# Row loads ahead of the weight stream, row normalisation around the first splits, and c apart from the other vectors

**Trace summary.** How to read it: one execution, slowest core, us unless ns; L and a number is a source line. 1 busy time by engine, 2 the same in 40 slices (tenths; PEclk the granted TensorE clock), 3 DMA queues, 4 the chain that set the end, 5 groups by cost and what they waited for, 6 DMA issues and landing times.

```text
span 2171.9 us, 30870 instructions
## 1 busy us (share of the span) xinstructions
PE 2075.9 (96%) x12230; PEld 1818.6 (84%) x12230; DVE 1371.8 (63%) x1766; ACT 1089.0 (50%) x1453; POOL 52.5 (2%) x60
## 2 busy tenths in 40 slices
PE   5999999999999998999998999999899999999996
PEld 3678888878889987999997888888798889998885
DVE  4764665557776656566765566666764755775555
ACT  6632455544444444434456666666454344774432
POOL 0000000000000000000000000010000000000001
PEclk9999999999999999999999899999999999999998
DMA  8963543338885565454464455555554456335552
GB/s 301 372 210 97 186 163 100 122 129 276 280 289 181 203 205 153 151 179 166 163 209 166 151 185 185 182 180 203 171 174 163 134 189 185 108 114 174 194 194 78
DMA packets 204990, 394.56 MB, mean 182 GB/s; under 512 B 6846, under 2 KB 26036, under 8 KB 202580
## 3 DMA queue, kind: packets, MB, share of 16 engines
q1 hardware_dynamic: 201312, 376.07, 51.5%
q0 software_dynamic: 2304, 15.30, 1.8%
q10 hardware_dynamic: 1268, 1.70, 0.3%
HBM read 390.88 MB, written 2.16 MB: 181 GB/s over the span
## 4 chain that ended last, share of the span: by engine, by line
PE 89%; DVE 6%; ACT 2%; issue 1%; DMA 1%; ACTq 0%; DVEq 0%; SPq 0%
PE ps L2055 13%; PE ps L2057 12%; PE ps L2056 12%; PE ps L2075 9%; PE ps L2067 8%; PE ps L2069 8%; PE ps L2068 8%; PE ps L2076 5%; DVE w_lo L1152 1%; PE ps L2155 1%; PE ps L2319 1%; PE ps L2297 1%; PE ps L2146 1%; ACT w_hi L503 1%; PE ps L2147 1%
## 5 line engine op out<-in xcount | busy, mean ns | idle before, releaser
L1152 DVE TENSOR_TENSOR w_lo<-raw,w_hi 128x1024 fp32r<-128x1024 f32 (+1 forms) x660 | 795.1, 1221 | 605.9 <-ACT w_hi L503 604.3
L503 ACT ACTIVATE w_hi<-raw 128x1024 fp32r<-128x1024 f32 (+1 forms) x660 | 684.1, 1051 | 673.1 <-PE ps L2057 348.6
L2067 PE MATMUL ps<-act,w_hi 128*128 128x256 f32 x1152 | 332.5, 289 | 4.2 <-DVE w_lo L1152 3.2
L2069 PE MATMUL ps<-act,w_lo 128*128 128x256 f32 x1152 | 325.9, 283 | 0.0
L2068 PE MATMUL ps<-act,w_hi 128*128 128x256 f32 x1152 | 325.8, 283 | 0.0
L2075 PE MATMUL ps<-act,w_hi 128*128 128x512 f32 x896 | 316.0, 398 | 4.7 <-DVE w_lo L1152 3.4
L2055 PE MATMUL ps<-w_hi,act 128*128 128x512 f32 (+1 forms) x640 | 252.5, 395 | 4.3 <-DVE w_lo L1152 4.3
L2076 PE MATMUL ps<-act,w_lo 128*128 128x256 f32 x896 | 250.9, 280 | 0.0
L2057 PE MATMUL ps<-w_hi,act 128*128 128x512 f32 (+1 forms) x640 | 248.0, 388 | 0.0
L2056 PE MATMUL ps<-w_lo,act 128*128 128x512 f32 (+1 forms) x640 | 247.6, 387 | 0.0
L2055 PE MATMUL ps<-w_hi,gated 128*128 128x512 f32 x576 | 227.0, 394 | 2.3 <-DVE gated L1902 1.4
(11 more groups left out here) (299 smaller groups left out, 2803.9 us busy)
## 6 DMA issues: line engine op xcount, KB each, us to landing
raw<-in_ssd_w_in SPq DMA_DIRECT2D x80, 1024.0 KB, 5.1
raw<-in_w_in SPq DMA_DIRECT2D x72, 1024.0 KB, 5.2
raw<-in_w_ada SPq DMA_DIRECT2D x48, 1024.0 KB, 6.4
raw<-in_dsa_w_in SPq DMA_DIRECT2D x36, 1024.0 KB, 5.0
raw<-in_ssd_w_out SPq DMA_DIRECT2D x32, 1024.0 KB, 5.0
raw<-in_dsa_w_out SPq DMA_DIRECT2D x32, 1024.0 KB, 5.1
raw<-in_w_out SPq DMA_DIRECT2D x16, 1024.0 KB, 5.1
raw<-in_w_proj_a SPq DMA_DIRECT2D x12, 1024.0 KB, 5.1
```

The source lines that it names most:

```text
L503: e.activation(w_hi[:, nth(u) % SPLIT, :, :w], raw[:, t % RAW, 2 * h:2 * h + 2, :w], ACT.Copy).then_inc(hi_done, 1)
L1152: e.tensor_tensor(w_lo[:, slot, :, :w], raw[:, t % RAW, 2 * h:2 * h + 2, :w], w_hi[:, slot, :, :w].bitcast(F32), ALU.subtract).then_inc(lo ...
L2067: e.matmul(o, wh, hi, start=first and f % 2 == 0, stop=False, skip_group_check=True)
L2069: ins = e.matmul(o, wl, hi, start=False, stop=last and f % 2 == 1, skip_group_check=True)
```

**Timings so far.**

| | before |
|---|---|
| time, median of three runs | 2174.11 us (2171.52 to 2177.59) |
| profiled execution, time / span | 2173.57 us / 2171.9 us |
| TensorE busy | 2075.9 us (96%) |
| VectorE busy | 1371.8 us (63%) |
| ScalarE busy | 1089.0 us (50%) |
| mean granted TensorE clock | 0.984 |
| first 40 us: TensorE busy, 0 to 20 / 20 to 40 us | 0.89 / 13.89 us |
| 20 to 40 us: ScalarE busy, DMA share | 19.72 us, 0.68 |

**Computes.**

```python
silu_c, silu_cc = silu(c), silu(c_ctx)
shift, scale, gate = split(silu_c @ w_ada + b_ada, 3)        # w_ada: 2048 x 6144
shift_c, scale_c, gate_c = split(silu_cc @ w_ada + b_ada, 3)
h  = rmsnorm(x,   norm_g) * (1 + scale)   + shift            # x:   256 x 2048
hc = rmsnorm(ctx, norm_g) * (1 + scale_c) + shift_c          # ctx: 256 x 2048
p  = h @ w_in                # and the keys and values of hc; then attention, gates,
...                          # a state-space block and a latent-attention block
```

**Modification.** The loads of x and the context are issued before the first weight tile instead of after two. ScalarE squares the rows and takes the root before the first split, and scales the row blocks between the first splits. c and c_ctx have a tile of their own (`t1`), loaded first on ScalarE's queue with the identity matrix, and are turned alone; the other eleven loads go out from the Pool queue, and TensorE turns those vectors behind the first unsplit tile.

```diff
             for n in range(FIRST["gate_a"]):
-                if n == 2:
+                if n == 0:
                     for t in range(TT):
                         sp.dma_start(x[:, t, :], a["x"][t * P:(t + 1) * P, :]).then_inc(S["rows_in"], 16)
...
@@ scalar @@
-            small(tables[:, 0:P], a["tables"][:, 0:P])
...
+            e.dma_start(t1[0:16, 0:128], row(a["c"])).then_inc(S["tables_in"], 16)
+            e.dma_start(t1[16:32, 0:128], row(a["c_ctx"])).then_inc(S["tables_in"], 16)
+            e.dma_start(tables[:, 0:P], a["tables"][:, 0:P]).then_inc(S["tables_in"], 16)
...
-            splits(0, 4)
...
             square(2)
             square(3)
-            nth_splits(4, 2)
             root(sm[:, 40:44], sm[:, 36:40], S["row_mean"], 1, S["row_root"])
+            nth_splits(0, 2)
             e.wait_ge(S["row_rstd"], 1)
             e.wait_ge(S["squares1"], 4)
             normalise(0)
-            nth_splits(6, 2)
             normalise(1)
-            nth_splits(8, 4)
+            nth_splits(2, 2)
             normalise(2)
+            normalise(3)
+            nth_splits(4, 6)
             h_copy(0)
-            normalise(3)
+            nth_splits(10, 2)
             nth_splits(12, 4)
...
@@ vector @@
             e.wait_ge(S["vec_turned"], 1)
-            e.tensor_copy(vec[:, :], ps[:, 4, 0:V_W]).then_inc(S["vec_ready"], 1)
+            e.tensor_copy(vec[:, V_C:V_C + 32], ps[:, 6, 0:32]).then_inc(S["vec_ready"], 1)
...
-            splits(0, 4)
...
-            nth_splits(4, 2)
             e.wait_ge(S["row_root"], 1)
             e.reciprocal(sm[:, 44:48], sm[:, 40:44]).then_inc(S["row_rstd"], 1)
-            nth_splits(6, 2)
+            nth_splits(0, 8)
             ada_rows(0)
             nth_splits(8, 8)
             ada_rows(1)
+            e.wait_ge(S["vec_turned"], 2)
+            e.tensor_copy(vec[:, 0:V_C], ps[:, 6, 0:V_C]).then_inc(S["vec_ready"], 1)
             nth_splits(16, 2)
+            e.wait_ge(S["vec_ready"], 2)
             modulate(0)
...
@@ gpsimd @@
+            small(t0[0:48, 0:128], row(a["b_ada"]))
...
+            small(tables[0:4, T_SEL:T_SEL + 2], a["tables"][0:4, T_SEL:T_SEL + 2])
@@ tensor @@
-            e.wait_ge(S["small_loaded"], 16 * 14)
...
+            e.wait_ge(S["tables_in"], 16 * 3)
+            e.transpose(ps[:, 6, 0:32], t1[0:32, 0:P], ident[0:32, 0:32]).then_inc(S["vec_turned"], 1)
+
+            def turn_vectors():
+
+                e.wait_ge(S["small_loaded"], 16 * 11)
...
             modulation(0, 0, 6)
             modulation_rest(0)
+            turn_vectors()
             modulation(1, 0, 2)
             turn_xn(0)
             turn_xn(1)
```

More of the change, by code:

```diff
@@ L526, in sqrt_table @@
                 fixed()
-                e.wait_ge(S["tables_in"], 64)
+                e.wait_ge(S["tables_in"], 16 * 7)
                 e.activation(sm[:, 43:44], tables[:, T_TRI + P:T_TRI + P + 1], ACT.Sqrt)
@@ L536, in _ @@
             n = 0
-            def small(dst, src):
-                e.dma_start(dst, src).then_inc(S["small_loaded"], 16)
-            small(tables[:, 0:P], a["tables"][:, 0:P])
             row = lambda v: v.rearrange("(c p) -> c p", p=P)
[L541 to L553, removed]
+            e.dma_start(t1[0:16, 0:128], row(a["c"])).then_inc(S["tables_in"], 16)
+            e.dma_start(t1[16:32, 0:128], row(a["c_ctx"])).then_inc(S["tables_in"], 16)
+            e.dma_start(tables[:, 0:P], a["tables"][:, 0:P]).then_inc(S["tables_in"], 16)
             cols = gated[:, 1, 16:24, :].rearrange("p a b -> p (a b)").rearrange("p (k m) -> p k m", m=P)
@@ L1966, in fixed, with small @@
             def fixed():
-                e.wait_ge(S["small_loaded"], 16 * 14)
+                e.wait_ge(S["small_loaded"], 16 * 11)
             def bc(dst, src, done):
                 e.dma_start(dst, src.partition_broadcast(P)).then_inc(done, 16)
+            def small(dst, src):
+                e.dma_start(dst, src).then_inc(S["small_loaded"], 16)
+            row = lambda v: v.rearrange("(c p) -> c p", p=P)
+            small(t0[0:48, 0:128], row(a["b_ada"]))
+            small(t0[48:64, 0:128], row(a["norm_g"]))
+            small(t0[64:96, 0:128], row(a["ssd_norm_g_2"]))
+            small(t0[96:100, 0:128], row(a["dsa_q_norm_g_2"]))
+            small(t0[100:102, 0:128], row(a["dsa_kv_norm_g_2"]))
+            small(t0[0:48, 128:256], row(a["ssd_conv_b_2"]))
+            small(t0[48:96, 128:256], row(a["ssd_conv_w_2"][0, :]))
+            small(t0[0:48, 256:384], row(a["ssd_conv_w_2"][1, :]))
+            small(t0[48:96, 256:384], row(a["ssd_conv_w_2"][2, :]))
+            small(t0[0:48, 384:512], row(a["ssd_conv_w_2"][3, :]))
+            small(tables[0:4, T_SEL:T_SEL + 2], a["tables"][0:4, T_SEL:T_SEL + 2])
             def stage(kv):
@@ L2129, in turn4 @@
                 return ins
[L2132 to L2137, removed]
+            e.wait_ge(S["tables_in"], 16 * 3)
+            e.transpose(ps[:, 6, 0:32], t1[0:32, 0:P], ident[0:32, 0:32]).then_inc(S["vec_turned"], 1)
+            def turn_vectors():
+                e.wait_ge(S["small_loaded"], 16 * 11)
+                o = 0
+                for n, rows in enumerate((102, 96, 96, 48)):
+                    ins = e.transpose(ps[:, 6, o:o + rows], t0[0:rows, n * P:(n + 1) * P], ident[0:rows, 0:rows])
+                    o += rows
+                ins.then_inc(S["vec_turned"], 1)
             cols = gated[:, 1, 16:24, :].rearrange("p a b -> p (a b)").rearrange("p (k m) -> p k m", m=P)
```

**After the run.** New time over old: 1.0015, so close to no change.

| | before | after |
|---|---|---|
| time, median of 20 runs each | 2176.68 us | 2179.37 us |
| ratio of the times | | 1.0015, 95% interval 1.0009 to 1.0022 |
| profiled span | 2171.9 us | 2177.9 us |
| first Pool copy, a fixed point of the program | 294.89 us | 296.82 us |

A forecast was written before the change was run, and what follows sets the result against it. ScalarE's order of work was taken to bound the first 40 us. A delay of 1.6 us plus 0.89 us of transposes, together 2.5, less 1.5 to 2.5 taken back, left about +0.4 on 2174.11: 2174.5 us, range 2167 to 2180.

The forecast's parts named there:

- ScalarE's order of work in the first 40 us bounds the kernel: First 40 us: PE (TensorE) multiplies four units, idles 5.79 us while ScalarE squares, gets the next unit at 31.58 us.
- what counts is when TensorE reaches the first unsplit tile, and what is added there: Behind the first unsplit tile, reached at 35.16 us before, PE (TensorE) was said to be nearly always busy.
- The terms of the sum: ScalarE's new order: squares end 17.1 us, splits from 19.1, split 4 near 31, PE gets it near 33.2, 1.6 later.
- squares of the rows: ScalarE, before the first split: context lands near 13.3 us, the last two squares take 3.8, ending at 17.1 us.
- Root and reciprocal: After the squares: about 2 us, so that splits 0 and 1 begin near 19.1 us.
- TensorE at unit 4: PE (TensorE) gets split 4, with a split and the subtraction, near 33.2 us instead of 31.58, 1.6 us later.
- The four vector transposes: On PE (TensorE), moved from before any product to behind the first unsplit tile: 0.89 us added there.
- the loss of 2.5 us in all: At the first unsplit tile: split 4's delay of 1.6 us and the vector transposes of 0.89 us together.
- I take back 1.5 to 2.5 us: Later, where loads are the limit: ScalarE, done with some 4 us of scaling, frees weight buffers sooner, regaining 1.5 to 2.5 us.
- The ways to a slower kernel that were named: Late vector loads or PE's (TensorE's) low clock around the first unsplit tile: near 2182 us; slower by over 0.3% had chance 0.09.
- vector loads from the Pool queue: Eleven loads landing so late behind 8 MB of bulk that PE (TensorE) waits after the first unsplit tile: near 2182 us.
- three short bursts: PE (TensorE), so fed before the first unsplit tile, might stay at its low clock there: near 2182 us.

**Why the prediction was right, and which terms were off.**

**The outcome and its main cause.** The kernel became 2.7 us slower by the medians (2176.68 to 2179.37 us, ratio 1.0015). The main cause is the place of the four scalings of the row blocks on ScalarE: 7.8 us of work ahead of splits 2 to 5 (split n is ScalarE's copy of weight unit n, counted from 0), so that TensorE, which wants those splits, starves. With the scalings alone put back among the later splits, and the loads, c and the squares left as changed, the kernel took 2170.67 us, 8.7 us less, and TensorE was at the first unsplit weight tile at 29.75 instead of 37.13 us. The change loses less than that against the kernel before because c, set apart, lets ScalarE begin earlier, which is worth 5.7 us by itself.

**That ScalarE's order of work in the first 40 us bounds the kernel: right.** In the changed kernel the first multiplication waits for a split until 22.87 us, then come pauses of 1.84 and 1.99 us, each ended by a split. The tile of split 4 was not what was late: with the scalings put back, at the same load order, split 4 ran at 24.83 us instead of 31.79. The windows of the changed kernel (us, then PE, PEld, DVE, ACT, POOL busy and counts, granted clock, DMA share, GB/s) show how local such a bound is:

```profile
20.00:40.00 20.00, 13.30 (x29) 8.34 (x30) 9.54 (x9) 17.67 (x16) 0.00 (x0) 0.91 0.74 248
```

ScalarE is busy half of the whole span, but 17.67 of these 20 us. The Trainium skill, Perfetto Trace Analysis, section Optimization Strategy, says that a kernel can have several regimes and that its most contended engine changes between them; this trace agrees. The same page, section Tensor Engine Instruction (MATMUL, LD_WEIGHTS), calls ScalarE's execution queue a strict FIFO; the split that began only when the scalings ended, at 31.79 us, agrees.

**That what counts is when TensorE reaches the first unsplit tile, and what is added there: right.** In the five kernels measured against the one before, the shift at that tile and the shift at the first Pool copy (a fixed point of the program near 295 us) are: +1.97 and +1.93 us for the change, -5.41 and -5.36 with the scalings put back, -5.39 and -6.26 for the kernel before with c apart alone, +0.44 and +1.58 for the change with the whole old order of ScalarE and VectorE put back, +0.11 and +0.09 for the kernel before with the load order alone. What is won or lost at that tile is carried on for 260 us, up to about a microsecond. The largest deviation upwards has its source at the tile itself: with the whole old order put back, its products and the vectors behind it took 5.21 us (35.60 to 40.81) against 4.12 before (35.16 to 39.28), with a granted clock of 0.50 from 37 to 38 us, where it was 0.83 before. The shift of the loads shows the same: the load that waits for the unsplit tile's buffer went out at 39.88 us before, at 41.56 with the change and at 33.37 with the scalings put back. In GB/s, 40 equal slices of the first 60 us, first the changed kernel, then the one with the scalings put back:

```profile
GB/s 0 140 401 396 386 402 394 371 396 381 381 389 392 380 388 390 224 306 345 1 93 370 236 0 127 390 182 0 63 370 410 399 389 384 382 382 40 265 408 399
```

```profile
GB/s 0 111 419 386 440 392 383 373 393 370 382 386 391 389 381 389 228 336 400 390 392 389 152 127 350 406 404 392 382 388 335 104 392 408 399 382 389 389 324 134
```

The changed kernel has three gaps of nothing between 28 and 42 us, while the next load waits for a buffer to be used up; from 26 to 43 us two such waits, 10.6 us in all, were ended by a split's low part and one, 5.9 us, by the products of the unsplit tile. The other kernel has no such gap (the kernel before has two, from 30 to 33 and from 37 to 41 us).

**The terms of the sum: near in total, in part by luck.** The prediction let the squares of the rows end at 17.1 us, when the context has landed; they ended at 19.0, because they stand behind c on ScalarE and c's identity matrix landed at 10.35 us. Root and reciprocal were put at 2 us and took 1.4. It had split 4 near 31 us, measured 31.79, and TensorE at unit 4 1.6 us later than before, measured 2.56. Of that 1.97 us were left at the unsplit tile, as the four products of unit 4 started 0.23 to 0.34 us apart and not 0.43 or more as in the kernel before. The four vector transposes cost 0.54 us there (41.37 to 41.91), not 0.89. So the loss of 2.5 us in all was right as a sum, of 1.6 and 0.9 us forecast against 1.97 and 0.54 measured, because the terms missed in opposite directions. The first product behind the vectors began 2.63 us later than the same product before (41.91, 39.28).

**The step that failed: "I take back 1.5 to 2.5 us".** ScalarE, done with the scalings early, was expected to free weight buffers sooner, and part of the 2.5 us to come back where the loads are the limit. Of 2.63 us only 0.70 came back: at the first Pool copy the kernel was still 1.93 us late. The buffers were not freed sooner. The twelve loads from the fifth weight tile to the sixteenth all went out later than before, by 1.7 to 6.0 us. The change had also moved splits 10 and 11 behind ScalarE's copy of the first turned row block, which must wait for TensorE: after split 9 ScalarE idled 6.51 us, and split 10 began at 45.86 us instead of 40.87. The load that waits for these two splits went out at 49.33 us instead of 45.12. First the kernel before, then the changed one:

```profile
40.87 2.01 ACT L503 ACTIVATE w_hi<-raw 128x1024 fp32r<-128x1024 f32 x2 [0.20 <-PE ps L2147]
```

```profile
44.94 1.03 ACT L565 ACTIVATE gatedf<-ps 128x1024 f32<-128x1024 f32 x1 [6.51 <-PE ps L2129]
45.86 2.00 ACT L503 ACTIVATE w_hi<-raw 128x1024 fp32r<-128x1024 f32 x2
```

Between the unsplit tile and the first Pool copy TensorE's pauses add up to 5.8 us before and 5.5 us after, so only 0.3 us of waiting went away. What the new place of splits 10 and 11 cost by itself no run shows; TensorE had no pause between 34.14 and 93 us. Hence about +3 us instead of +0.4. The measured 2179.37 us lie within 0.3% and inside the range of 2167 to 2180 us, with 0.6 us to spare; the forecast started from 2174.11 us, the median of three runs, where 20 runs give 2176.68.

**The ways to a slower kernel that were named: wrong.** The vector loads from the Pool queue took 6 to 8 us each and had landed long before they were turned at 41.37 us; nothing waited for them. TensorE, fed in three short bursts, did run slowly, but that did not cost the time. In the first two bursts, from 22.87 and from 28.46 us, its products started 0.43 us apart, the pace at which they start from 36 to 37 us, where a clock of 0.50 was granted. The profile's granted clock does not show the slow pace in these bursts, for it reads 1.00 there (windows of the changed kernel):

```profile
29.00:31.00 2.00, 2.00 (x6) 1.56 (x5) 0.54 (x1) 2.00 (x2) 0.00 (x0) 1.00 0.20 31
36.00:37.00 1.00, 1.00 (x4) 0.81 (x3) 1.00 (x2) 0.63 (x1) 0.00 (x0) 0.50 0.73 94
```

Behind each of the two bursts TensorE paused for a split, 1.84 and 1.99 us, and ScalarE worked up to that split without a pause; a faster clock would have made these two waits longer and nothing earlier. From unit 4 to the end of the unsplit tile TensorE took 7.23 us (34.14 to 41.37), against 7.70 before (31.58 to 39.28). The real way to a worse time lay in ScalarE's order, which the sum already had.

**What the change could have brought.** Setting c apart is worth 5.7 us by itself (2170.77 us): the first splits start at 9.94 instead of 17.87 us. Loading the rows first is worth nothing by itself (2176.79 us), and next to c apart it costs 5.6 us (2176.36 us with the old order of ScalarE), as the first weight tile then lands at 17.5 us and ScalarE waits 6.09 us for it. Squaring the rows in that wait regains it (2170.67 us with the scalings behind six splits, no better than c apart alone), and the scalings between the first splits lose it again, and 3 us more. The prediction never asked what the earlier c was worth alone; the first waits, 15.97 us for the vectors and then 5.79 us behind the squares, had shown that something was to be had.

**What to carry to other kernels.**

At the start of a pipeline, give the engine that feeds TensorE first what TensorE waits for, and put work whose result is wanted later, here the scalings, behind it: with the same 7.8 us of work ahead of splits 2 to 5 the kernel took 8.7 us longer than with it among the later splits. When a change has several parts, price each alone and in pairs from the waits: here one part was worth -5.7 us, one nothing, and the two together nothing. To follow a small shift in a long kernel, take a fixed point of the program behind the changed stretch rather than the end.

**What the runs showed of the hardware.**

- The small loads beside bulk were not quick here; no run has them without bulk. c, 8 KB, issued at 0.88 us with the 4 MB of rows, took 3.1 us to land, c_ctx 5.4 and the identity matrix, 64 KB, 8.5 us. The identity matrix still landed before the context (11.3 us), which another queue had been given at about the same time. The Trainium skill, DMA: Bandwidth & Descriptors, section Issuing engines are not separate DMA queues, says that loads of all issuing engines share the same 16 DMA engines and interleave; the traces agree, as with eleven loads moved to the Pool queue and the order of the bulk as before (c apart alone) the first 20 us stayed at 345 GB/s.
- TensorE's pace differed between kernels that fed it differently. With the scalings put back, fed without a pause from 22.69 us, its matmuls went from 0.43 to 0.23 us apart at 25.81 us, and the unsplit tile's products ran from 29.75 to 33.18 us, 3.4 us. In the changed kernel, with two pauses before it, the same products took 4.2 us (37.13 to 41.37), with a clock of 0.50 granted from 36 to 38 us, the 1.2 GHz level, and 1.00, the 2.4 GHz level, from 39 us on. The granted clock of the profile can read 1.00 where the matmuls run at the slow pace: from 23 to 25 us it is 1.00 in both kernels, while matmuls start 0.43 us apart.
